# A fused encoder layer: prompt attention scores from per-head 96-row keys kept in DRAM instead of from the shared 128-row latent and a padded rotary part

## The diff under test

Scores of the prompt are made from each head's own keys: 64 rows `W_uk[h].T @ ckv` and the 32 rotary rows below them, 96 rows in all. When the front of a pair of key blocks is done, TensorE makes them (`key_heads`), VectorE puts them into `k8` with the rotary rows repeated for 8 heads, and one DMA writes 2 x 96 x 1024 bf16 to DRAM. For query block p, pairs 0 to p are loaded back in a ring of three SBUF tiles, 136 loads of 384 KB in all, 16 stores. The ring lies where KT and krT were. The query is no longer multiplied by W_uk for the prompt; the streams still use the latent form, with one small product more. The set-up drops 16 transposes, 16 products and their evictions. The first prompt score waits for the streams' attention to end, since the ring takes their space. PLAN is a new table, with two more steps per front.

```diff
+KLOADS = [(_p, _m) for _p in range(NOWN) for _m in range(_p + 1)]
...
+    _at = KLOADS[_n - 2] if _n >= 2 else (0, 0)
+        KISSUE.setdefault(max(_at, (_p, 0)) if _m == _p else _at, []).append(_n)
...
 TensorE, a unit
-            pe.matmul(st[:, :], t.KT[:, ks], t.qlatT[par][:, hh * 4:hh * 4 + 4, :].rearrange("p h t -> p (h t)"), start=True, stop=False)
-            ins = pe.matmul(st[:, :], t.krT[:, ks], t.qrT[par][:, hh * 4:hh * 4 + 4, :].rearrange("p h t -> p (h t)"), start=False, stop=not last)
+            if i % 4 == 0:
+                pe.wait_ge(s[f"d_k8r{ld % 3}"], 16 * (ld // 3 + 1))
+            for j in range(4):
+                ins = pe.matmul(st[:, j * 128:(j + 1) * 128], t.k8r[ld % 3][0:96, kb % 2, hh * 4 + j, :], t.q8[par][0:96, hh * 4 + j, :],
+                                start=j == 0, stop=j == 3 and not last)
...
 TensorE, the front
+    def q_keys(q, hh):
+        for j in range(4):
+            h, cols = 4 * hh + j, slice(j * 128, (j + 1) * 128)
+            pe.matmul(m[:, cols], t.qr_pad[:, h, :], t.ident_bf[:], start=True, stop=False)
+            for cc in range(2):
+                ins = pe.matmul(m[:, cols], t.W_qn[:, cc, h, :], t.cqnT[:, cc, :], start=False, stop=cc == 1)
+    def key_heads(i, hh, n):
+        m, _ = take(0, "s_kxc", 2 * (i - 1) + hh + 1)
+        pe.wait_ge(s["s_kt"], i + 1)
+        for j in range(2):
+            h = 4 * hh + 2 * j
+            ins = pe.matmul(m[:, j * n:(j + 1) * n], t.W_uk[:, h:h + 2, :].rearrange("p h e -> p (h e)"), t.ckvT[:, 0:n], start=True, stop=True)
-    def q_rope_tr(q):
-        for h in range(8):
-            ins = pe.transpose(mb[0:32, h * 128:(h + 1) * 128], t.qr_bf[:, h, :], t.ident_bf[:])
...
 VectorE, the front
+    def key_evict(q, i, hh):
+        for r0, h0 in ((0, 4 * hh), (64, 4 * hh + 1)):
+            src = bank[M[0]][r0:r0 + 64, 0:2 * n].rearrange("p (h b k) -> p h b k", h=2, b=nb)
+            ins = dve.tensor_copy(k8[0:64, 0:nb, h0:h0 + 3:2, :].rearrange("p b h k -> p h b k"), src)
+    def key_rope(q, i):
+        for b in range(len(blocks_of(q))):
+            ins = dve.tensor_copy(k8[64:96, b, :, :], t.krT2[64:96, b * 128:(b + 1) * 128].unsqueeze(1).to_broadcast([32, 8, 128]))
...
 SyncE
+    def key_store(q, i):
+        sp.wait_ge(s["s_k8"], i)
+        sp.dma_start(out=t.k8_dram[k0:k0 + nb].rearrange("b p n -> p b n"),
+                     in_=(t.k8_early if q <= 2 else t.k8_late)[0:96, 0:nb].rearrange("p b h k -> p b (h k)")).then_inc(s["d_k8w"], 16)
+    def key_load(ld):
+        sp.wait_ge(s["d_k8w"], 16 * (m + 2))
+        if ld >= 3:
+            p3, m3 = KLOADS[ld - 3]
+            sp.wait_ge(s["s_S"], FIRST["p", p3] + 4 * m3 + 4)
+        elif ld:
+            sp.wait_ge(s["s_S"], END["s", 3])
+        sp.dma_start(out=t.k8r[ld % 3][0:96].rearrange("p b h k -> p b (h k)"),
+                     in_=t.k8_dram[2 * m:2 * m + 2].rearrange("b p n -> p b n")).then_inc(s[f"d_k8r{ld % 3}"], 16)
```

More of the change, by code:

```diff
@@ L27 @@
 SAMPLE, PRE = -2, -1
-NA = 23
+NA = 25
 NLRU = 17
@@ L59, in key_block, with kload_of @@
     return b - 1 if b else NB
+KLOADS = [(_p, _m) for _p in range(NOWN) for _m in range(_p + 1)]
+KISSUE = {}
+for _n, (_p, _m) in enumerate(KLOADS):
+    _at = KLOADS[_n - 2] if _n >= 2 else (0, 0)
+    if _n:
+        KISSUE.setdefault(max(_at, (_p, 0)) if _m == _p else _at, []).append(_n)
+def kload_of(p, m):
+    return p * (p + 1) // 2 + m
 def quarter_place(n):
@@ L130 @@
[L130 to L135, removed]
@@ new lines @@
+    "mffamxmfmfbaammammff",
+    "aammammmbmamamafxbafbbbmffmmxmbbmammffmaafmaabamammbaamfmxwabawbbff",
+    "wmaamabwwbbfwbmmxbwbmwmaammfawafmwffmamafxaaaaafbwafaambwffbaabwamxmabababwafwfbfbf",
+    "awbbbmwwmmbbwwwwffbwwafwwabmmwawmmwamawwwammwamxwbwxwmfmaawmaaawafmfbmbbawawffawawbaffwwafbmbfwwmwwfwwawfffawbbfaabf",
+    "wfaafwbmmbwfbafwababwbfmfwafmamfwmammwmffawffbmawaafbwbaaawfafbaawafbfaabwfabamwbawwbaababwwmwbwwbbwaffwwambwmbfwmaf",
+    "bffmwwmwmfbfmmfwbamamffwwbawbbwmwamfwmfwbmffmwaamfawfmaffwbafbawwwfwaaaafmfwwmmwffawawwffafbawff",
@@ new lines @@
+    "ffaafbwfaabffwaff",
+    "aafmfwbfbffbwffbbwfmmfbfmwfmfawmfafmmamwfafbwbfmfbawffbbawffaaaafafwfaaafwafafwmfabffabbwfbfafamwfafafwfabfwffbwfambwbwf"
+    "fwbwwabbbwmff",
+    "fmfmwwmwwbfmamfbwmwffbmwabfmbwfmffbwffwmfmfwwfwfafwmffaaaaffmmwfwfmafawffwfwbfwaffaawaffwffawaffawfbaawwfmfabafmffwfmfff"
+    "wbffwafbaf",
+    "mffwbbffwfafwffbawfafbwfbfwmfbmfmwfmfmawaffmmamwffbawbfmafbwamffawfmaafafawafbfawfaafwaffmbbabffbwbafbfaaffwffaffawabffa"
+    "wffbfwbfmwfbwmmffwbwwbfbf",
+    "fwmbmfwwfbmwfmawfafmwbmwfamffawmfwfamwfbfwbmfwfafmaamffwaffawffmwawmaffwffmbfawfmafwaffafwffawffbawwffawwffaafbbfwfbfaaf"
@@ L151 @@
+    "fwbafafwffwfbfbwffbwffawfbf",
+    "ffwmmffbwfmfmbwfmfwfbfmwaffwbammafbfwfafwffwffwffwmffwffmmbawfafawwfbwafaafwafwwwffaamawafawfmfbwfabffmawffaabfwfwfbfafa"
+    "fwfwabbfffffafffmffmfbfwf",
+    "bfmwfbwfwmmfmfmffwmbbwbbbwmmfwmfwwmfmmwfwmwmwfmmfwfwfffwffwfwffwffbwffwffwfwfwfbfwffwfbfwffwffwbffwfwwwfbfwfwwfwwffwwbfb"
+    "wfwwffwwwfwwffffffffffff",
+    "mmmwmmmwwwwwmmwwwwmmmmwmmmmwwwwwwwwwwwwwwwwwwwwwwwwwwwwwwwwwwwwwwwwwwwwwwwwwwwwwwwww",
 )
@@ L274, in declare @@
     t.front_off.append(sb_ptr[0])
-    t.W_ql = sb("W_ql", [128, 2, 8, 128], BF16)
+    t.W_qn = sb("W_qn", [128, 2, 8, 128], BF16)
     t.W_qr = sb("W_qr", [128, 2, 8, 32], BF16)
     t.W_uv = sb("W_uv", [128, 4, 128], BF16)
+    t.gates_off = sb_ptr[0]
+    t.W_uk = sb("W_uk", [128, 8, 64], BF16)
     t.Wa_bd = sb("Wa_bd", [128, 4, 128], BF16)
     t.Wi_bd = sb("Wi_bd", [128, 4, 128], BF16)
+    t.ckvT = sb("ckvT", [128, 256], BF16)
+    t.krT2 = sb("krT2", [128, 256], BF16)
+    assert sb_ptr[0] - t.gates_off == 4096
     t.gpostmix = sb("gpostmix", [128, D], F32)
@@ L297, in declare @@
     t.attn_off = [sb_ptr[0] + 4096 * n for n in range(6)]
-    t.KT = sb("KT", [128, NX * 128], BF16)
-    t.krT = sb("krT", [128, NX * 128], BF16)
+    t.keys = sb("keys", [128, 2, NX * 128], BF16)
+    t.KT, t.krT = t.keys[:, 0, :], t.keys[:, 1, :]
+    t.k8r = [t.keys[:, :, 1024 * n:1024 * n + 1024].rearrange("p b (h k) -> p b h k", h=8) for n in range(3)]
+    t.k8_late = t.keys[:, :, 3072:4096].rearrange("p b (h k) -> p b h k", h=8)
     t.V = sb("V", [128, NX, 130], BF16)
@@ L324, in declare @@
     t.cqnT = sb("cqnT", [128, 2, 128], BF16)
-    t.qr_bf = sb("qr_bf", [128, 8, 32], BF16)
+    t.qr_r = sb("qr_r", [128, 8, 32], F32)
+    t.qr_s = sb("qr_s", [128, 8, 32], F32)
+    t.qr_pad = sb("qr_pad", [128, 8, 128], BF16)
     t.hstate = sb("hstate", [128, 4], F32)
@@ L329, in declare @@
     t.y_lruT = [sb(f"y_lruT{i}", [128, 4, 128], BF16) for i in range(2)]
-    t.attn_off += [sb_ptr[0], sb_ptr[0] + 4096]
-    t.qlatT = [sb(f"qlatT{i}", [128, 8, 128], BF16) for i in range(2)]
-    t.qrT = [sb(f"qrT{i}", [128, 8, 128], BF16) for i in range(2)]
+    t.attn_off += [sb_ptr[0]]
+    t.q8 = [sb(f"q8{i}", [128, 8, 128], BF16) for i in range(2)]
     t.qlatT_s = t.KT[:, 1024:2048].rearrange("p (h t) -> p h t", h=8)
-    t.qrT_s = t.krT[:, 1024:2048].rearrange("p (h t) -> p h t", h=8)
+    t.q8_s = t.krT[:, 1024:2048].rearrange("p (h t) -> p h t", h=8)
     t.PT = [sb(f"PT{i}", [128, 512], BF16) for i in range(3)]
@@ L446, in setup_over @@
     eng.wait_ge(s["s_wout"], 8)
-    eng.wait_ge(s["s_prod"], 16)
-    eng.wait_ge(s["s_tr"], 24)
+    eng.wait_ge(s["s_tr"], 8)
+    eng.wait_ge(s["s_qls"], 2)
     eng.wait_ge(s["s_sp"], 1)
@@ L477, in start @@
         n = 0
-        jobs = [uq4[:, c, h, 0:64] for c in range(2) for h in range(8)]
-        jobs += [ukv3[:, h, 0:64] for h in range(8)]
-        for src in jobs:
+        for h in range(8):
             if n >= 2:
                 pe.wait_ge(s["s_trc"], n - 1)
-            pe.transpose(bank[6 + n % 2][0:64, 0:128], src, t.ident_f[:]).then_inc(s["s_tr"], 1)
+            pe.transpose(bank[6 + n % 2][0:64, 0:128], ukv3[:, h, 0:64], t.ident_f[:]).then_inc(s["s_tr"], 1)
             n += 1
-        pe.wait_ge(s["s_trc"], 24)
-        n = 0
-        for c in range(2):
-            for h in range(8):
[L489 to L492, removed]
+        pe.wait_ge(s["s_trc"], 8)
         pe.wait_ge(s["s_win"], 8)
@@ L561, in q_tr, with q_lat_sample @@
         ins.then_inc(s["s_cqt"], 1)
-    def q_lat(q, hh):
+    def q_keys(q, hh):
         m, _ = take(0, "s_qlc", 2 * q + hh + 1)
-        pe.wait_ge(s["s_cqnT"], q + 1)
+        pe.wait_ge(s["s_qrbf"], q + 1)
         for j in range(4):
+            h, cols = 4 * hh + j, slice(j * 128, (j + 1) * 128)
+            pe.matmul(m[:, cols], t.qr_pad[:, h, :], t.ident_bf[:], start=True, stop=False)
             for cc in range(2):
-                ins = pe.matmul(m[:, j * 128:(j + 1) * 128], t.W_ql[:, cc, 4 * hh + j, :], t.cqnT[:, cc, :], start=cc == 0, stop=cc == 1)
+                ins = pe.matmul(m[:, cols], t.W_qn[:, cc, h, :], t.cqnT[:, cc, :], start=False, stop=cc == 1)
         ins.then_inc(s["s_ql"], 1)
+    def q_lat_sample(hh):
+        m, _ = take(0, "s_qlsc", hh + 1)
```

(93 more changed lines are left out.)

148 lines of the change are left out of this document (69 added, 79 removed).

## What the kernel has to compute

```python
q = einsum('btr,rhe->bthe', rms_norm(c_q, g_q), w_uq)     # 8 heads, 64 + 32
q_nope, q_rope = q[..., :64], apply_rope(q[..., 64:], cos, sin)
w_uk, w_uv = w_ukv[..., :64], w_ukv[..., 64:]
q_lat = einsum('bthn,rhn->bthr', q_nope, w_uk)            # 128 per head
s = (einsum('bqhr,bkr->bhqk', q_lat, ckv)
     + einsum('bqhe,bke->bhqk', q_rope, krope)) * 96 ** -0.5
p = softmax(where(mask, s, -1e30))                        # mask by chunks of 64 frames
o_mla = einsum('bthr,rhv->bthv', einsum('bhqk,bkr->bqhr', p, ckv), w_uv)
mix = concat([y_lru, o_mla]) @ w_out ; x = x + rms_norm(mix)
x = x + rms_norm(square(relu(rms_norm(x) @ w_up)) @ w_down)
```

## Where the time went without the edit

| | before |
|---|---|
| time, median of 3 executions | 1407.79 us (1404.03 to 1475.75) |
| profiled execution | 1408.17 us, span of its slowest core 1406.6 us |
| spans of the 8 cores | 1395.3 to 1406.6 us |
| TensorE matmul busy | 1241.1 us, 88% |
| TensorE weight load busy | 962.5 us, 68% |
| ScalarE busy | 852.8 us, 61% |
| VectorE busy | 643.6 us, 46% |
| GpSimd busy | 238.9 us, 17% |
| DMA moved | 227.79 MB, mean 162 GB/s |
| score matmuls of the prompt | 2 lines x 544, 207.0 and 206.9 us busy |

### Its profile

One profiled execution on the slowest core, in us unless ns is written; L12 is line 12 of the kernel. 1 busy time (PEld: TensorE's weight loads), 2 busy tenths in 40 slices (PEclk: granted clock), 3 DMA queues, 4 the chain that ended last, 5 costly groups with the idle time before them and its releaser, 6 DMA issues.

```text
span 1406.6 us, 34911 instructions; the slowest of 8 cores (1395.3 to 1406.6 us)
## 1 busy us (share of the span) xinstructions
PE 1241.1 (88%) x11700; PEld 962.5 (68%) x11700; DVE 643.6 (46%) x1302; ACT 852.8 (61%) x1830; POOL 238.9 (17%) x251
## 2 busy tenths in 40 slices
PE   3477776774889999999999999999999999999977
PEld 1356563653677877787777877777877777777656
DVE  3245556533545556457445544446334334361222
ACT  3177775461636556668686768686766767656522
POOL 3112110221003203201220122001310221003103
PEclk9999997997989999999999999999999999999999
DMA  7958889989666575554553644244535543258895
GB/s 207 165 97 148 111 123 153 193 194 148 136 177 196 187 225 160 161 173 159 162 160 115 197 140 153 82 151 142 174 108 165 161 136 113 82 174 275 204 284 188
DMA packets 100090, 227.79 MB, mean 162 GB/s; under 512 B 40656, under 2 KB 47440, under 8 KB 99920
## 3 DMA queue, kind: packets, MB, share of 16 engines
q1 hardware_dynamic: 75056, 203.36, 48.8%
q0 software_dynamic: 24864, 22.20, 13.3%
HBM read 235.99 MB, written 28.52 MB: 188 GB/s over the span
## 4 chain that ended last, share of the span: by engine, by line
PE 73%; DMA 13%; DVE 4%; ACT 4%; issue 4%; SPq 1%; POOL 0%; DVEq 0%; ACTq 0%; POOLq 0%
PE bank L812 16%; PE bank L793 14%; DMA wr<-wff_bf 8%; PE bank L713 8%; PE bank L696 7%; PE bank L697 7%; PE bankM L533 3%; PE bankM L546 2%; DMA stg_in<-w_in 2%; PE bankM L617 2%; PE bankM L619 2%; DMA krc<-ckr 2%; DMA x<-xp_all 1%; PE bankM L514 1%; PE bank L743 1%
## 5 line engine op out<-in xcount | busy, mean ns | idle before, releaser
L1048 ACT ACTIVATE PT<-bank 128x512 bf16<-128x512 f32 x576 | 335.8, 595 | 116.7 <-PE bank L697 76.8
L812 PE MATMUL bank<-wr,hid 128*128 128x256 bf16 x2072 | 259.9, 278 | 32.6 <-DMA wr<-wff_bf 31.4
L793 PE MATMUL bank<-xn2T,wr 128*128 128x256 bf16 x2048 | 248.3, 275 | 17.2 <-DMA wr<-wff_bf 14.7
L1562 POOL TENSOR_TENSOR hid<-rl 128x512 bf16<-128x512 f32 (+1 forms) x144 | 154.6, 1076 | 593.7 <-ACT rl L1087 523.6
L713 PEld LDWEIGHTS bank<-V,PT 128*128 128x128 bf16 x2176 | 167.0, 98 | 119.6 <-issue 2.6
L812 PEld LDWEIGHTS bank<-wr,hid 128*128 128x128 bf16 x2072 | 200.2, 100 | 62.5 <-issue 34.9
L793 PEld LDWEIGHTS bank<-xn2T,wr 128*128 128x128 bf16 x2048 | 196.7, 99 | 45.3 <-issue 20.5
L713 PE MATMUL bank<-V,PT 128*128 128x129 bf16 x2176 | 210.6, 220 | 0.8 <-ACT PT L1048 0.8
L696 PE MATMUL bank<-qlatT,KT 128*128 128x512 bf16 x544 | 207.0, 380 | 0.7 <-ACT PT L1048 0.5
L697 PE MATMUL bank<-qrT,krT 128*128 128x512 bf16 x544 | 206.9, 380 | 0.0
L1087 ACT ACTIVATE rl<-bank 128x512 f32<-128x512 f32 x128 | 76.5, 598 | 115.7 <-PE bank L793 114.5
(11 more groups left out here) (190 smaller groups left out, 1802.7 us busy)
## 6 DMA issues: line engine op xcount, KB each, us to landing
wr<-wff_bf SPq DMA_DIRECT2D x259, 512.0 KB, 4.4
x_in<-xp_all SPq DMA_DIRECT2D x33, 512.0 KB, 6.0
wff_bf<-w_ffn POOLq DMA_DIRECT2D x16, 1024.0 KB, 16.1
wt<-wff_bf SPq DMA_DIRECT2D x29, 512.0 KB, 9.3
x<-xp_all SPq DMA_DIRECT2D x16, 512.0 KB, 5.9
y_own<-ff_sb SPq DMA_DIRECT2D x16, 512.0 KB, 4.1
stg_in<-w_in SPq DMA_DIRECT2D x8, 720.0 KB, 5.7
V<-cckv POOLq DMA_DIRECT2D x16, 256.0 KB, 6.2
```

The lines of the kernel that those rows point to most:

```text
L793: ins = pe.matmul(out[:, f2 * n:(f2 + 1) * n], w[:, ch, f2 * 128:(f2 + 1) * 128], t.xn2T[:, ch, 0:n], start=ch == 0, stop=ch == 7)
L812: ins = pe.matmul(out[:, tt * 256:(tt + 1) * 256], t.hid[:, fc, tt * 128:(tt + 1) * 128], w[:, fc % 8, :], start=fc == 0 and tt == 0, stop ...
L1048: act.activation(t.PT[u % 3][:, 0:n], src, AF.Exp, scale=ATTN_SCALE).then_inc(s["s_P"], 1)
L1562: pool.tensor_tensor(t.hid[:, 2 * i:2 * i + 2, 0:n], r, r, ALU.mult).then_inc(s["s_hid"], 1)
```

## A guess before measuring

The prediction took TensorE to bound the kernel from 400 us on and transfers before; 109 us saved, 8 us of key making and some 5 us of set-up left about 105, so 1408 - 105 + 15 = 1318 us, range 1290 to 1355.

## On the chip

The edit saved 3.1% of the run time.

The changed kernel took 0.9686 of the time of the kernel before, with a 95% interval of 0.9622 to 0.9751: about 44 us less, 1359.94 and 1365.68 us beside some 1407 us. Executions in which the cores of one die ran at a lower granted clock (1481.06 and 1486.8 us of the changed kernel, 1475.75 us of the kernel before) are left out of every ratio here. The forecast was 1318 us, 90 less, with a range that ended at 1355. The direction held, the size was half.

The account below looks back on a forecast made before the run.

Parts of the forecast that it names:

- The unit: Prompt attention: four score matmuls of 128 columns take 0.23 us instead of 0.43 for two, giving back 0.20 us per unit.
- The forecast's way to a slower kernel: Prompt units: unhidden weight loads, eight short matmuls at 0.1 us each, kernel about 1480 us; slower by over 2%: 0.05.
- What was added: TensorE: 8 us for making keys; set-up shorter by some 5 us at most; VectorE has room for its copies.
- making the keys: TensorE in each of 17 fronts: 4 matmuls of 256 columns at 0.11 us, 8 us in all.
- a shorter set-up: Set-up: worth some 5 us at most, since input weights are awaited there anyway.
- the give-back: New waits from 136 loads, 16 stores, a shared issue queue, rings of three and ScalarE's share near 0.8: 15 us.
- 109 us of saved matmul time: Prompt attention on TensorE: 544 units each give back 0.20 us, 109 us in all.
- the share of the DMA engines: Over about 800 us: some 60 MB more, 75 GB/s beside 144, puts the DMA share at about 0.7 or 0.75.
- transfers bound the kernel before 400 us: Before 400 us: transfers bound it, at clock 0.83 and DMA share 0.81; few units lie there.
- full clock after 400 us: From 400 us on: TensorE is busy 100 of 100 us at full clock, where nearly all prompt units run.

## Afterwards

### Why the time fell by half of the forecast

**The unit was right.** A unit of prompt attention is 128 keys by 128 queries by 4 heads; there are 544. The forecast was that four score matmuls of 128 columns over 96 rows take 0.23 us where two of 512 columns took 0.43, with every weight load hidden. Starts in the trace after lie 0.22 or 0.23 us apart, and a unit takes 0.46 instead of 0.66 us. TensorE's matmul busy time fell by 98 us. The forecast's way to a slower kernel, weight loads that no longer hide, did not come about.

**What was added cost nothing in the sum.** The forecast had 8 us for making the keys and 5 back from a shorter set-up. With the bytes of the key loads taken away, the changed kernel took 0.9542 of the time before, and the swap of the score matmuls alone in the kernel before 0.9543. So key making, the other set-up and the new table of steps cancel out in the total. They do not cancel in each stretch: the new table had the attention of the streams end at 216.7 us instead of 194.2, and the end after the last query block was 8 us shorter. The forecast had neither, so that the sum is nearly right is in part luck.

**The step that failed is the give-back, put at 15 us.** The forecast took 109 us of saved matmul time as saved time, since TensorE was busy 100 of 100 us, and gave back 15 for new waits. By the 0.205 us that a unit did save, 544 units should have brought 112 us; 44 were measured, so the give-back was about 68 (61 where the forecast's own sum has 15, since it went on from 105). Two runs part it:

- *48 us: the swap alone does not give what TensorE saves.* This is the main cause, and it is measured: in the kernel before, with its own table of steps, its keys in SBUF and no transfer added, the swap alone gave 64 us (0.9543, 0.9493 to 0.9593) of the 112. The engines behind TensorE did not get faster with it. In query blocks 4 to 15, where 504 of the 544 units lie, the swap took 107.5 us of columns off TensorE, and the gaps between its matmuls grew from 13.1 to 50.7 us. A busy share of 100% had shown which engine was last, and not how far behind it the others stood. The greatest part, 24 of the 37.6 us, is waits for ScalarE: before scores for the exponential, and before feed-forward up steps for the relu that frees their one PSUM bank, about 1.2 us there and back, which two units of 0.66 us covered and two of 0.46 do not. With ScalarE doing half the columns and the weight chunks cut to one row of 128, these waits fell from 27.9 to 6.3 us, and the swap was worth 82 us instead of 64. So 18 us of the 48 are shown by that run. Which of its two cuts gave them was not run in that kernel, but the waits for weight chunks, 3.5 us, were small there. Of the 30 that stay, some 11 are in the gaps of fronts and output mixes, most of them waits for VectorE (16.6 us instead of 5.8), and some 6 in the early stretch, where 40 units should have given 8 us and block 3 ended at 400.2 us instead of the 402.7 of the kernel before with light chunks. These two shares are read from the traces; no run took them away.
- *20 us: the bytes of the key loads.* With each cut to one row of 96 the changed kernel fell from 0.9686 to 0.9542. The forecast had these waits in its 15 us, so their size was nearly right. It put them on the stretch where TensorE was full, with the share of the DMA engines forecast at 0.7 or 0.75; it came to 0.80. There the key loads show less in waits for keys (0.8 us) than in waits for the weight chunks that travel beside them: 19.0 us, and 9.1 with the key loads cut to one row. Some 8 of the 20 lie elsewhere, in ten loads before block 3 ended, one of which took 44.21 us beside the weight casts. The Trainium skill, "DMA: Bandwidth & Descriptors", section "Issuing engines are not separate DMA queues", states that transfers from SyncE and from GpSimd end up on the same 16 DMA engines and interleave; this trace agrees, with an input load of 35.8 us and a key load of 44.21 us beside GpSimd's casts, where the input load took 5.0 us in the kernel before and the median key load 6.5.

**In the changed kernel one wait steps in for another.** ScalarE with half the columns left the time where it was (0.9672 beside 0.9686): its waits for ScalarE fell from 19.3 to 6.8 us in blocks 4 to 15, those for weight chunks rose from 19.0 to 23.9, and block 3 ended 3 us later. Weight chunks of one row widened the distance to the kernel before from 44 to 53 us only, and left the waits for ScalarE.

**The early stretch was left out of the sum.** The forecast said that transfers bound the kernel before 400 us, and then took the change to cost nothing there, counted 8 us for the 40 units in it, and even a set-up shorter by some 5 us. On the mean of 8 cores query block 3 ended 19 us later (443.3 instead of 424.3 us). About 22 us were lost by the end of the streams, before any prompt key was loaded. The trace points to the new table's order, by which the first weight casts were issued at 46.3 and 81.5 us instead of 129.9, and a 1 MB cast and cached rows of the streams moved beside an input load (35.8 us instead of 5.0, and TensorE 28.0 us idle for it). That order was not undone in a run, so this part is argued from the trace.

**The clock took some more.** The slowest core's mean granted clock was 0.943 instead of 0.967, and 0.74 between 200 and 300 us, where it had been 0.88. TensorE was granted 1.2 GHz from 228 to 249 us and from 266 to 286 us, and it sat idle from 231 to 244 and from 261 to 277 us. By the distances between starts, matmuls at 1.2 GHz cost about 31 us before block 3 ended, 8 more than the 22 before, and 4 instead of 1 in blocks 4 to 15 (mean of six cores). With the swap alone they cost 29 us in the early stretch, 7 more, which used up most of the 8.6 us of columns that the swap took off TensorE there: block 3 ended at 426.1 us instead of 424.3. The forecast reckoned with full clock after 400 us, which nearly held, and did not count a lower clock before it, which both kernels with the cheaper units show.

### What to carry to other kernels

A busy share of 100% says where to save, not how much a saving is worth: before taking the whole sum, look how long each hand-over to the next engine takes, and by how much the work between covers it. Here a third less per unit uncovered a 1.2 us round trip through one PSUM bank and others besides, and only 57% of the saved time came through, by the swap alone. Ask of a new table of steps and of new transfers what they meet in the stretch that another engine bounds; here ten added loads cost it 8 us or more, and the saving on TensorE gave it nothing. Test the arithmetic alone in the old kernel, without the data movement that pays for it: it is one edit, and it parts the two questions.

### What the runs showed of the hardware beyond that

- Matmuls of 128 columns over 96 rows and of 129 over 128, in turns of four, each with its own weights, start every 0.057 us at full clock, 16 in a row; a 96-row weight load takes 99 ns in the records and hides all the same.
- Plain loads took about seven times as long where casts issued from GpSimd moved beside them: 512 KB in 35.8 us instead of 5.0, 384 KB in 44.21 us beside a median of 6.5. No run took the casts away.
- Taking 130 MB of weight chunks from the kernel before brought 31 us, and 21.6 of them before its block 3 ended (402.7 us instead of 424.3); the stretch of blocks 4 to 15, at a DMA share near 0.5, gained 2.5 us. In the changed kernel, at a share of 0.8, the same cut gained 16 us in that stretch.
